# The order of work at two borders between a row projection and the next norm, in a two-block transformer kernel

## The chip, the cores and the metric

One core of a Trainium2 chip. The metric is the device time of one execution in microseconds (us), the median of several.

## The reference

Two transformer blocks in float32 on 512 tokens of width 1024. Around the change it computes

```python
# first block
mixed = jnp.concatenate([attn_out, conv_out], axis=-1) @ w_out          # 1024 -> 1024
h = h + rms_norm(mixed, mix_post_g)
hn = rms_norm(h, ffn_pre_g)
ff = (jax.nn.silu(hn @ w_gate) * (hn @ w_up)) @ w_down                  # 1024 -> 2816 -> 1024
h = h + rms_norm(ff, ffn_post_g)
# second block
xn = rms_norm_2(h, norm1_g)
proj = xn @ w_in                                                        # c_kv and q_idx first here ("ci")
...
h = h + merged @ w_o
hn = rms_norm_2(h, norm2_g)
h = h + peer(hn, ...)
```

## The kernel before

Every float32 product is split in three matmuls: high by high, high by low, low by high. Weights come in units of 128x1024; ScalarE casts a unit to its high part (WH), GpSimd or VectorE subtracts to get its low part (WL), and there are three slots for each (NR = NW = 3): a unit is cast when the unit three before it is done, which TensorE signals as it begins the one after that. w_out and w_down make token tiles of 128 rows by 512 columns, in two halves of columns; the second half's last two units run tile by tile (`rows_tail`), so that tiles end one after the other. ScalarE and VectorE then take each tile through the post norm, the residual sum and the pre norm (`rows_and_norm`, one such function on each of the two), and TensorE transposes the scaled rows (`turned`, two tiles at a time), whose high and low parts (XH, XL) feed the next projection. Border n = 1 lies behind w_out (w_gate, w_up follow, in `by_halves`), n = 2 behind w_down (the unit group "ci" follows, in `natural`), n = 3 behind w_o. The low parts of the second and third unit behind a border are VectorE's (`NORM_LOWS`), after the first half of the XL's.

Of the kernel before, what the change touches and what calls it, by code (L numbers as in the profile page):

```python
# [18 lines left out]
NT = T // P  # L19
D = 1024  # L20
KD = D // P
# [115 lines left out]
def block_pair_kernel(nc, A, onehot_rows, inv_freq, out):  # L137

    ctx = ExitStack()
    with ctx:  # L140
# [5 lines left out]
        def s(name):  # L146
            if name not in sems:
                sems[name] = ctx.enter_context(nc.semaphore(name))
            return sems[name]
# [18 lines left out]
        def frees(key):  # L168
            return s(f"free{number[key] % 8}")
# [198 lines left out]
        def tiles_of(half):  # L368
            return (2 * half, 2 * half + 1)
# [81 lines left out]
        def _(pe):  # L451
# [57 lines left out]
            def turned(n, half):  # L509

                for t in tiles_of(half):
                    pe.wait_ge(s("rows_scaled"), n * NT + t + 1)
                for pair in range(KD // 2):
                    out = take("xt", n, half, pair)
                    for j in range(2):
                        for i, t in enumerate(tiles_of(half)):
                            at, c = (2 * j + i) * P, 2 * pair + j
                            mm = pe.transpose(out[:, at:at + P], yN[:, t, c * P:(c + 1) * P], ident[:, :])
                    full(mm, "xt", n, half, pair)

            def by_halves(n, keys, between=None):

                outs = {}

                def part(i, half):
                    unit_key, key = keys[i]
                    if half == 0:
                        outs[i] = take(*key)
                    wh, wl = unit_views(unit_key)
                    tok = half_of_tokens(half)  # L530
                    for k in range(KD):
                        if k % 2 == 0:
                            wait_read(pe, ("xt", n, half, k // 2))
                        mm = split(outs[i][:, tok], wh[:, k, :], wl[:, k, :], XH[:, k, tok], XL[:, k, tok], k == 0,
                                   k == KD - 1, begins=k == 0 and half == min(i, 1))
                    if half == 1:
                        full(mm, *key)

                turned(n, 0)
                if between:  # L540
                    between()
                for i in range(len(keys)):
                    part(i, 0)
                    if i == (0 if n else 1):
                        turned(n, 1)
                for i in range(len(keys)):
                    part(i, 1)

            def rows_part(name, h, i, outs, xs, last, made, tokens=range(NT), begins=True, ready=None):
# [3 lines left out]
                for t in tokens:  # L553
# [9 lines left out]
                    if i == last:  # L563
                        full(mm, *made, h, t)

            def rows_tail(name, outs, xs, last, made):

                for t in range(NT):
                    rows_part(name, 1, last - 1, outs, xs, last, made, (t,), t == 0)
                    rows_part(name, 1, last, outs, xs, last, made, (t,), t == NT - 1)  # L570

            def rows_of(name, made, xs, last, first=0, outs=None, ready=None):

                outs = outs or {}
                for i in range(first, last + 1):
                    rows_part(name, 0, i, outs, xs, last, made, ready=ready)
                outs = {}
                for i in range(last - 1):
                    rows_part(name, 1, i, outs, xs, last, made)
                rows_tail(name, outs, xs, last, made)  # L580

            def prepare():
                pe.wait_ge(s("ident_made"), 2)
# [124 lines left out]
            def natural(name, between):  # L708

                def part(j, tokens, begins=True):  # L710
                    wh, wl = unit_views((name, j))
                    for t in tokens:
                        tok = slice(t * P, (t + 1) * P)
                        if name == "ci" and t % 2 == 0:
                            wait_read(pe, ("xt", 2, t // 2, j))
                        for i in range(2):
                            k = 2 * j + i
                            mm = split(outs[t][:, :], XH[:, k, tok], XL[:, k, tok], wh[:, i, :], wl[:, i, :], k == 0,
                                       k == KD - 1, begins=begins and i == 0 and t == tokens[0])
                        if j == 3:  # L720
                            full(mm, name, t)

                if name == "ci":
                    turned(2, 0)
                    outs = [take(name, t) for t in tiles_of(0)]
                    part(0, tiles_of(0))
                    turned(2, 1)
                    part(1, tiles_of(0), False)
                    outs += [take(name, t) for t in tiles_of(1)]
                    part(2, tiles_of(0), False)  # L730
                    part(0, tiles_of(1), False)
                    part(1, tiles_of(1))
                    part(2, tiles_of(1))
                    part(3, range(NT))
                    return
                outs = [take(name, t) for t in range(NT)]
                for j in range(4):
                    part(j, range(NT))
                    if j in between:
                        index_scores(between[j])  # L740
# [436 lines left out]
        def _(act):  # L1177
# [3 lines left out]
            def cast_to(key_or_u, ahead=2):  # L1181

                u1 = key_or_u if type(key_or_u) is int else unit_at[key_or_u] + ahead
                while cast[0] <= min(u1, len(units) - 1):
                    u = cast[0]
                    k, n, parts = units[u]
                    arrived[u % NR] += 16 * len(parts)
                    act.wait_ge(s(f"w_landed{u % NR}"), arrived[u % NR])
                    if u >= NW:
                        act.wait_ge(s("w_begun"), u - NW + 2)  # L1190
                    act.activation(WH[:, u % NW, 0:k * n], wraw[:, u % NR, 0:k * n], ACT.Copy).then_inc(s("w_hi"), 1)  # L1191
                    cast[0] += 1
# [142 lines left out]
            def rows_and_norm(name, j, last, gain):  # L1335

                n = j + 1
                root_table()
                if j < 2:
                    cast_to((name, 0, last), 1)  # L1340
                    for t in range(NT):
                        row_square(j, 0, t)
                cast_to((name, 1, last), 1)
                for t in range(NT):
                    if j < 2:
                        row_square(j, 1, t)
                        row_root(j, t)
                    if t:
                        norm_root(n, t - 1)
                cast_to((name, 1, last), 2)  # L1350
                high_half(n, 0, gain, range(KD // 2))
                norm_root(n, NT - 1)
                high_half(n, 0, gain, range(KD // 2, KD))
                cast_to((name, 1, last), 3)
                if n == 3:
                    for q in range(4):
                        src = wait_full(act, ("sk", q))
                        act.activation(skT[:, 4 * q:4 * q + 4, :].rearrange("p a b -> p (a b)"), src[:, :],
                                       ACT.Copy).then_inc(frees(("sk", q)), 1)
                high_half(n, 1, gain)  # L1360
# [303 lines left out]
        def _(dve):  # L1664
# [51 lines left out]
            def rows_and_norm(j, gain):  # L1716

                n = j + 1
                if j < 2:
                    dve.wait_ge(s("post_row_landed"), 16 * (j + 1))  # L1720
                    for t in range(NT):
                        gained(j, 0, t)
                    dve.tensor_scalar(half_mean, half_sum, 1.0 / D, EPS, ALU.mult, ALU.add).then_inc(s("half_means"), 1)
                else:
                    for t in range(NT):
                        add_directly(0, t)
                for t in range(NT):
                    if j < 2:
                        gained(j, 1, t)
                        add_rows(j, t)  # L1730
                    else:
                        add_directly(1, t)
                    if t:
                        scale_rows(n, t - 1)
                low_half(n, 0, gain, range(KD // 2))
                scale_rows(n, NT - 1)
                low_half(n, 0, gain, range(KD // 2, KD))
                for j in range(2):
                    low(NORM_LOWS[2 * (n - 1) + j + 1], s("w_norm"))
                low_half(n, 1, gain)  # L1740
# [720 lines left out]
```

## Time and profile before

| what | value |
|---|---|
| median of 3 runs | 2152.76 us (2151.41 to 2159.43) |
| the profiled execution's own time, and its span | 2153.32 us, 2151.4 us |
| TensorE matmuls busy (PE) | 2117.8 us, 98% |
| TensorE weight loads (PEld) | 1835.9 us, 85% |
| VectorE (DVE), ScalarE (ACT), GpSimd (POOL) busy | 67%, 40%, 49% |
| chain that ended last: PE's share | 86% |
| granted TensorE clock, mean | 0.997 |
| 228 to 242 us: PE, DVE, ACT busy of 14.00 us | 10.25, 12.78, 12.14 us |
| 600 to 616 us: PE, DVE, ACT busy of 16.00 us | 13.21, 14.91, 12.40 us |
| starts of neighbouring 512-column matmuls in the w_out tail | 226.48, 226.72, 226.95 us |

Busy shares are averages over the span. What a border costs is seen in the idle time in front of TensorE's instructions there. A matmul's end is modelled; the pace is read from starts.

### The profile page before, as it was taken

The numbers are of one execution on the slowest core, as the hardware profiler recorded it, in microseconds if no ns is written. First come the engines' busy times: TensorE is split into PE (matmuls) and PEld (weight loads), VectorE is DVE, ScalarE is ACT, GpSimd is POOL, SyncE is SP. The second block draws the span as 40 slices with busy tenths as digits, with TensorE's granted clock in tenths as the row PEclk, the third lists the DMA queues.
The fourth block names the chain that finished last, engine by engine and source line by source line (L and its number), as shares of the span: only waits on it lengthen the run. The fifth ranks groups of instructions, "written<-read, shape, count | busy, mean of one in ns | idle before, by whom it ended". The sixth has DMA issues, their size and how long they took to land.

```text
span 2151.4 us, 29125 instructions
## 1 busy us (share of the span) xinstructions
PE 2117.8 (98%) x10648; PEld 1835.9 (85%) x10648; DVE 1443.6 (67%) x2713; ACT 857.9 (40%) x1306; POOL 1044.5 (49%) x573
## 2 busy tenths in 40 slices
PE   9989999999999999999999999999999999999999
PEld 7757888888877877899999999999998888888887
DVE  5973411110054995369999777787768899999997
ACT  5354522231264454253334444444443333333332
POOL 1203244443423333435466888888864445554441
PEclk9999999999999999999999999999999999999999
DMA  5202344444432222333346899998899999999996
GB/s 180 89 19 69 98 118 127 118 119 116 117 115 77 79 73 74 118 110 117 117 145 202 257 278 319 284 313 257 260 302 352 367 378 374 376 389 374 367 379 235
DMA packets 240489, 444.14 MB, mean 206 GB/s; under 512 B 102459, under 2 KB 152028, under 8 KB 240220
## 3 DMA queue, kind: packets, MB, share of 16 engines
q1 hardware_dynamic: 152060, 299.07, 41.7%
q0 software_dynamic: 55488, 134.83, 19.2%
q10 hardware_dynamic: 32800, 8.39, 1.8%
q8 instruction: 85, 1.39, 0.3%
q14 instruction: 56, 0.46, 0.1%
HBM read 397.71 MB, written 44.50 MB: 206 GB/s over the span
## 4 chain that ended last, share of the span: by engine, by line
PE 86%; DVE 7%; ACT 2%; POOL 2%; DMA 2%; issue 1%; SPq 0%; DVEq 0%; ACTq 0%; POOLq 0%
PE bank L469 27%; PE bank L473 27%; PE bank L472 27%; PE bank L951 2%; POOL gate_matrices L1151 1%; DVE m L1980 1%; DMA wraw<-in_peer_u 1%; PE bank L923 1%; DVE xn L1981 1%; PE bank L645 1%; ACT sc L1302 1%; POOL y L1160 1%; PE bank L860 0%; DVE sc L1839 0%; DVE isc L1981 0%
## 5 line engine op out<-in xcount | busy, mean ns | idle before, releaser
L1140 POOL TENSOR_TENSOR WL<-wraw,WH 128x1024 fp32r<-128x1024 f32 x171 | 437.0, 2559 | 720.3 <-ACT WH L1191 720.3
L1191 ACT ACTIVATE WH<-wraw 128x1024 fp32r<-128x1024 f32 x411 | 434.9, 1060 | 625.3 <-PE bank L469 369.8
L469 PE MATMUL bank<-XH,WH 128*128 128x384 f32 (+2 forms) x1864 | 667.6, 358 | 6.9 <-DVE XL L1695 3.6
L473 PE MATMUL bank<-XH,WL 128*128 128x384 f32 (+2 forms) x1864 | 656.7, 352 | 0.0
L472 PE MATMUL bank<-XL,WH 128*128 128x384 f32 (+2 forms) x1864 | 656.5, 352 | 0.0
L469 PEld LDWEIGHTS bank<-XH,WH 128*128 128x128 f32 x1864 | 350.6, 188 | 39.3 <-issue 6.3
L472 PEld LDWEIGHTS bank<-XL,WH 128*128 128x128 f32 x1864 | 350.8, 188 | 28.8 <-issue 0.7
L473 PEld LDWEIGHTS bank<-XH,WL 128*128 128x128 f32 x1864 | 350.4, 188 | 28.8
L2298 DVE TENSOR_TENSOR WL<-wraw,WH 128x1024 fp32r<-128x1024 f32 x240 | 292.9, 1221 | 79.7 <-ACT WH L1191 79.1
L469 PE MATMUL bank<-WH,GH 128*128 128x512 f32 x768 | 298.9, 389 | 0.0
L472 PE MATMUL bank<-WL,GH 128*128 128x512 f32 x768 | 298.8, 389 | 0.0
L473 PE MATMUL bank<-WH,GL 128*128 128x512 f32 x768 | 298.8, 389 | 0.0
L1160 POOL DMA_INDIRECT y<-in_peer_v,gidx x128 | 199.1, 1555 | 203.7 <-DVE hN L2317 187.5
L1151 POOL DMA_INDIRECT gate_matrices<-scat_gate,scat_at x128 | 243.1, 1899 | 42.6 <-issue 37.8
L1160 POOL DMA_INDIRECT y<-in_peer_u_rows,gidx x128 | 160.8, 1256 | 106.6 <-DVE gdot L2309 74.7
L2309 DVE CUSTOM_DVE_ANT_0 y<-y,x_nat 128x1024 f32<-128x1024 f32 x128 | 155.9, 1222 | 79.1 <-DMA y<-in_peer_u_rows,gidx 78.8
L469 PEld LDWEIGHTS bank<-WH,GH 128*128 128x128 f32 x768 | 144.1, 188 | 30.1 <-issue 0.3
L472 PEld LDWEIGHTS bank<-WL,GH 128*128 128x128 f32 x768 | 144.1, 188 | 30.0
L473 PEld LDWEIGHTS bank<-WH,GL 128*128 128x128 f32 x768 | 144.1, 188 | 29.9
L2317 DVE SCALAR_TENSOR_TENSOR hN<-y,gdot,hN 128x1024 f32<-128x1024 f32 x128 | 163.7, 1279 | 3.0
L1905 DVE TENSOR_TENSOR y<-bank,y 128x512 f32<-128x512 f32 x22 | 15.2, 692 | 208.2 <-PE bank L473 208.2
L1589 ACT ACTIVATE ac<-bank 128x384 f32<-128x384 f32 x122 | 59.7, 490 | 231.4 <-PE bank L473 231.3
(313 smaller groups left out, 2562.7 us busy)
## 6 DMA issues: line engine op xcount, KB each, us to landing
wraw<-in_peer_u SPq DMA_DIRECT2D x128, 512.0 KB, 4.9
wraw<-in_peer_v SPq DMA_DIRECT2D x128, 512.0 KB, 7.5
activations<-ac SPq DMA_DIRECT2D x122, 192.0 KB, 3.7
ar<-activations SPq DMA_DIRECT2D x122, 192.0 KB, 4.9
gr<-gate_matrices SPq DMA_DIRECT2D x124, 128.0 KB, 6.3
wraw<-in_w_gate SPq DMA_DIRECT2D x22, 512.0 KB, 3.8
wraw<-in_w_up SPq DMA_DIRECT2D x22, 512.0 KB, 3.7
wraw<-in_w_down SPq DMA_DIRECT2D x22, 512.0 KB, 3.6
```

What stands on the lines that cost most here:

```text
L469: mm = pe.matmul(out, wh, xh, start=first, stop=False)
L472: pe.matmul(out, wh, xl, start=False, stop=False)
L473: return pe.matmul(out, wl, xh, start=False, stop=last)
L951: mm = pe.matmul(out[:, r * P:(r + 1) * P], hots[:, q, 1, r, :], hots[:, q, 0, r, :], start=True, stop=True)
L1140: pool.tensor_tensor(WL[:, u % NW, 0:m], wraw[:, u % NR, 0:m], WH[:, u % NW, 0:m].bitcast(F32), ALU.subtract).then_inc(s("w_lo"), 1)
L1151: pool.indirect_dma_start(out=gate_cells[:, :], out_offset=bass.IndirectOffsetOnAxis(ap=scat_at[:, k:k + 1], axis=0), in_=scat_gate[:, k:k ...
L1160: pool.indirect_dma_start(out=gathered[:, row % NGATHER, :], out_offset=None, in_=(u_rows if row < HS else v_rows)[:, :], in_offset=bass.I ...
L1191: act.activation(WH[:, u % NW, 0:k * n], wraw[:, u % NR, 0:k * n], ACT.Copy).then_inc(s("w_hi"), 1)
L1589: act.activation(ac[:, x % NAC, :] if x < SENT else kept[:, x - SENT, :], src[:, 0:TD], ACT.Gelu_apprx_tanh).then_inc(frees(("a", x)), 1)
L2298: dve.tensor_tensor(WL[:, u % NW, 0:k * n], wraw[:, u % NR, 0:k * n], WH[:, u % NW, 0:k * n].bitcast(F32), ALU.subtract).then_inc(made, 1)
L2309: dve.tensor_tensor_reduce(out=at, in0=at, in1=x_nat[:, :], scale=1.0, scalar=0.0, op0=ALU.mult, op1=ALU.add, accum_out=gdot[:, row:row + ...
L2317: dve.scalar_tensor_tensor(out=hN[:, NTD, :], in0=at, scalar=gdot[:, row - HS:row - HS + 1], in1=hN[:, NTD, :], op0=ALU.mult, op1=ALU.add) ...
```

## The change

At n = 1 and 2, `rows_and_turns` takes the last three units of the second column half tile by tile, and transposes tiles 0 and 1 in front of the last tile's last unit. The second turn (tiles 2 and 3) comes one part of the next projection later. ScalarE and VectorE finish the norm of tiles 0 and 1 without waiting for the next tile's squares, cast the first unit of the next matrix after tile 1's norm instead of before the squares, and do the first half of XH and XL between tiles 2 and 3. n = 3 keeps its order.

```diff
@@ by_halves (TensorE)
-                turned(n, 0)
+                if n != 1:
+                    turned(n, 0)
...
-                    if i == (0 if n else 1):
+                    if i == (0 if n == 3 else 1):
                         turned(n, 1)
...
+            def rows_and_turns(name, outs, xs, last, made):
+
+                for t in range(NT):
+                    for i in range(last - 2, last + 1):
+                        if t == NT - 1 and i == last:
+                            turned(made[1] + 1, 0)
+                        rows_part(name, 1, i, outs, xs, last, made, (t,), t == (0 if i == last - 2 else NT - 1))
+
@@ rows_of (TensorE)
-                for i in range(last - 1):
+                turning = made[1] < 2
+                for i in range(last - 2 if turning else last - 1):
                     rows_part(name, 1, i, outs, xs, last, made)
-                rows_tail(name, outs, xs, last, made)
+                (rows_and_turns if turning else rows_tail)(name, outs, xs, last, made)
@@ natural (TensorE)
                 if name == "ci":
-                    turned(2, 0)
                     outs = [take(name, t) for t in tiles_of(0)]
                     part(0, tiles_of(0))
+                    part(1, tiles_of(0), False)
                     turned(2, 1)
-                    part(1, tiles_of(0), False)
@@ rows_and_norm (ScalarE); the else branch keeps the old order
-                cast_to((name, 1, last), 1)
...
+                if j < 2:
+                    cast_to((name, 1, last), 0)
+                    for t in range(NT):
                         row_square(j, 1, t)
                         row_root(j, t)
+                        if t < 2:
+                            norm_root(n, t)
+                        if t == 1:
+                            cast_to((name, 1, last), 1)
+                        if t == 2:
+                            high_half(n, 0, gain, range(KD // 2))
+                    norm_root(n, 2)
+                    cast_to((name, 1, last), 2)
+                    high_half(n, 0, gain, range(KD // 2, KD))
+                    norm_root(n, NT - 1)
@@ rows_and_norm (VectorE); the else branch keeps the old order
+                if j < 2:
+                    for t in range(NT):
                         gained(j, 1, t)
                         add_rows(j, t)
+                        if t < 2:
+                            scale_rows(n, t)
+                        if t == 2:
+                            low_half(n, 0, gain, range(KD // 2))
+                    scale_rows(n, 2)
+                    low_half(n, 0, gain, range(KD // 2, KD))
+                    scale_rows(n, NT - 1)
```

## Rows read from the trace of the kernel before

**Rows 1.** Timeline, w_out border, TensorE: start, duration, instruction, idle before and releaser
```profile
228.46 1.94 PE L518 MATMUL bank<-ident,y 128*128 128x128 f32 x16 [1.11 <-DVE y L1687]
...
232.50 0.35 PE L469 MATMUL bank<-XH,WH 128*128 128x256 f32 x1 [2.10 <-DVE XL L1695]
...
235.36 0.39 PE L469 MATMUL bank<-XH,WH 128*128 128x256 f32 x1 [1.20 <-DVE XL L1695]
```

**Rows 2.** Timeline, w_out border: first cast of the next matrix, low parts of weights
```profile
216.48 1.06 ACT L1191 ACTIVATE WH<-wraw 128x1024 fp32r<-128x1024 f32 x1 [4.39 <-PE bank L469]
...
217.62 2.39 POOL L1140 TENSOR_TENSOR WL<-wraw,WH 128x1024 fp32r<-128x1024 f32 x1 [3.05 <-ACT WH L1191]
...
236.00 2.35 DVE L2298 TENSOR_TENSOR WL<-wraw,WH 128x1024 fp32r<-128x1024 f32 x2
```

**Rows 3.** Timeline, w_down border: first matmul of the next projection, low parts
```profile
604.69 0.47 PE L469 MATMUL bank<-WH,XH 128*128 128x512 f32 x1 [2.10 <-DVE XL L1695]
...
608.20 2.35 DVE L2298 TENSOR_TENSOR WL<-wraw,WH 128x1024 fp32r<-128x1024 f32 x2
```

More of the change, by code:

```diff
@@ L1342, in rows_and_norm @@
                         row_square(j, 0, t)
-                cast_to((name, 1, last), 1)
-                for t in range(NT):
-                    if j < 2:
+                if j < 2:
+                    cast_to((name, 1, last), 0)
+                    for t in range(NT):
                         row_square(j, 1, t)
                         row_root(j, t)
-                    if t:
+                        if t < 2:
[8 more added lines that the diff above has]
+                    norm_root(n, NT - 1)
+                else:
+                    cast_to((name, 1, last), 1)
+                    for t in range(1, NT):
                         norm_root(n, t - 1)
[L1350 to L1353, printed above, removed]
+                    cast_to((name, 1, last), 2)
+                    high_half(n, 0, gain, range(KD // 2))
+                    norm_root(n, NT - 1)
+                    high_half(n, 0, gain, range(KD // 2, KD))
                 cast_to((name, 1, last), 3)
@@ L1726, in rows_and_norm @@
                         add_directly(0, t)
-                for t in range(NT):
-                    if j < 2:
+                if j < 2:
+                    for t in range(NT):
                         gained(j, 1, t)
                         add_rows(j, t)
-                    else:
-                        add_directly(1, t)
[L1733 to L1737, printed above, removed]
+                        if t < 2:
[5 more added lines that the diff above has]
+                    scale_rows(n, NT - 1)
+                else:
+                    for t in range(NT):
+                        add_directly(1, t)
+                        if t:
+                            scale_rows(n, t - 1)
+                    low_half(n, 0, gain, range(KD // 2))
+                    scale_rows(n, NT - 1)
+                    low_half(n, 0, gain, range(KD // 2, KD))
                 for j in range(2):
```

## The prediction

> TensorE bounds the kernel: 98% of the span, the other engines cost time only where it waits. At the w_out border it idles 1.11 us before the first transposes, 2.10 and 1.20 us before the next projection's first matmuls [rows 1]; at the w_down border 2.10 us [rows 3] and, by the same chain, about 1.1. That is some 7.6 us, the most that the change can win.
>
> It does lift those waits: the first turned tiles are scaled while TensorE still works on tile 3. But it moves other work behind. A tail lasts 72 matmuls at 0.233 us, 16.8 us, so the w_out tail begins near 210.5. Its last unit's low part is ready at 217.62 - 3.05 = 214.57, 4.1 us later [rows 2]. Before, it was wanted 7.0 us after that begin, now 2.8: a new wait of 1.3 us at each border. With three weight slots the next matrix's first cast must now wait until tile 3 reaches the second-last unit, so ScalarE, in order, stalls until about 14.5 us into the tail instead of 6; the first low half comes 1 us late. Then VectorE scales tile 3 and only afterwards makes the low parts of the next two units [rows 2, 3]. Before, TensorE filled that time with the second turn; now it wants the second unit first. I count 5 us of waiting there at w_down, and 3.3 plus 1.8 us at w_out.
>
> Sum per border, new waits less old: w_out 1.3 + 1.0 + 5.1 - 4.4 = +3.0; w_down 1.3 + 1.0 + 5.2 - 3.5 = +4.0 (0.3 of it the old wait on the same low part). Rounded down for slack in my ScalarE order, +6 us: 2158.5 us.
>
> Strongest way to the other side: were ScalarE and VectorE to run 3 us earlier than I chain them, the second unit would be ready in time to spare most of that wait and the time would be 2149 us.
>
> Predicted 2158.5 us, range 2153 to 2163. Chances: faster by over 0.5% 0.02, within 0.5% 0.87, slower by over 0.5% 0.11.

## The result and the profile after

The changed kernel takes 2161.2 us (median of 9 executions, 2159.3 to 2167.08) where the kernel before, run beside it, takes 2153.36 us: a ratio of 1.0033, 95% interval 1.0024 to 1.0042. That is 7.1 us slower by the ratio, and the interval lies clear of 1.

| | before | after |
|---|---|---|
| profiled execution's time, span | 2153.32, 2151.4 us | 2161.2, 2159.4 us |
| PE busy | 2117.8 us | 2121.1 us |
| mean granted TensorE clock | 0.997 | 0.995 |
| w_out stretch | 247.55 - 205.29 = 42.26 us | 250.56 - 205.85 = 44.71 us |
| w_down stretch | 624.95 - 537.98 = 86.97 us | 633.73 - 540.99 = 92.74 us |

A border is measured here by a stretch between two ScalarE instructions that both kernels have: from the last square of the first column half to the first read of the next projection. The next two fences hold these landmarks, from the timeline of ScalarE, before and then after (start, duration, instruction, idle before).

```profile
205.29 0.60 ACT L1216 ACTIVATE sq<-bank 128x512 f32<-128x512 f32 x1 [0.71 <-PE bank L473]
...
247.55 0.60 ACT L1375 ACTIVATE y<-bank 128x512 f32<-128x512 f32 x1 [5.62 <-PE bank L473]
...
537.98 0.60 ACT L1216 ACTIVATE sq<-bank 128x512 f32<-128x512 f32 x1 [0.71 <-PE bank L473]
...
624.95 0.37 ACT L1400 ACTIVATE vga<-bank 128x256 f32<-128x256 f32 x1
```

```profile
205.85 0.60 ACT L1225 ACTIVATE sq<-bank 128x512 f32<-128x512 f32 x1 [0.71 <-PE bank L473]
...
250.56 0.60 ACT L1396 ACTIVATE y<-bank 128x512 f32<-128x512 f32 x1 [2.72 <-PE bank L473]
...
540.99 0.60 ACT L1225 ACTIVATE sq<-bank 128x512 f32<-128x512 f32 x1 [0.71 <-PE bank L473]
...
633.73 0.37 ACT L1421 ACTIVATE vga<-bank 128x256 f32<-128x256 f32 x1
```

The stretches grew by 2.45 and 5.77 us, 8.2 together, against 8.0 of the span. In this pair of executions the rest of the kernel is not the place of the loss.

At the w_out border of the changed kernel (timeline, all engines; answers to [rows 1, 2]):

```profile
211.60 1.06 ACT L1200 ACTIVATE WH<-wraw 128x1024 fp32r<-128x1024 f32 x1 [3.17 <-PE bank L469]
212.74 2.38 POOL L1149 TENSOR_TENSOR WL<-wraw,WH 128x1024 fp32r<-128x1024 f32 x1 [0.43 <-ACT WH L1200]
215.17 0.50 PE L469 MATMUL bank<-WH,fH 128*128 128x512 f32 x1 [1.14 <-POOL WL L1149]
...
226.85 1.06 ACT L1200 ACTIVATE WH<-wraw 128x1024 fp32r<-128x1024 f32 x1 [1.13 <-PE bank L469]
...
227.76 1.91 PE L518 MATMUL bank<-ident,y 128*128 128x128 f32 x16
227.99 2.39 POOL L1149 TENSOR_TENSOR WL<-wraw,WH 128x1024 fp32r<-128x1024 f32 x1 [12.87 <-ACT WH L1200]
229.35 2.12 DVE L1734 SCALAR_TENSOR_TENSOR hN<-y,rst,hN 128x1024 f32<-128x1024 f32 x1
...
232.40 0.36 PE L469 MATMUL bank<-XH,WH 128*128 128x256 f32 x1 [1.33 <-DVE XL L1716]
...
236.76 0.47 PE L469 MATMUL bank<-XH,WH 128*128 128x256 f32 x1 [2.69 <-DVE XL L1716]
...
238.26 2.35 DVE L2327 TENSOR_TENSOR WL<-wraw,WH 128x1024 fp32r<-128x1024 f32 x2
```

The first turn (L518) no longer waits. In its place stand the wait for the last unit's low part (1.14), for the first XL (1.33) and for the second half of XL (2.69): 5.16 us, where [rows 1] had 4.41. The clock falls behind the last of them (0.72 from 236 to 242 us, below).

At the w_down border of the changed kernel (same view; answers to [rows 3]):

```profile
589.64 0.50 PE L469 MATMUL bank<-WH,fH 128*128 128x512 f32 x1 [1.08 <-POOL WL L1149]
...
602.35 1.91 PE L518 MATMUL bank<-ident,y 128*128 128x128 f32 x16
...
605.70 0.60 ACT L1225 ACTIVATE sq<-bank 128x512 f32<-128x512 f32 x1 [0.84 <-PE bank L473]
...
606.98 0.47 PE L469 MATMUL bank<-WH,XH 128*128 128x512 f32 x1 [1.31 <-DVE XL L1716]
...
612.17 0.76 DVE L1708 TENSOR_SCALAR y<-hN,rst 128x1024 f32<-128x1024 f32 x1
612.84 2.36 DVE L2327 TENSOR_TENSOR WL<-wraw,WH 128x1024 fp32r<-128x1024 f32 x2
...
614.12 0.79 PE L469 MATMUL bank<-WH,XH 128*128 128x512 f32 x1 [4.16 <-DVE WL L2327]
614.71 0.63 PE L472 MATMUL bank<-WL,XH 128*128 128x512 f32 x1
...
616.84 0.63 PE L469 MATMUL bank<-WH,XH 128*128 128x512 f32 x1
...
617.27 0.63 PE L472 MATMUL bank<-WL,XH 128*128 128x512 f32 x1
...
619.31 1.91 PE L518 MATMUL bank<-ident,y 128*128 128x128 f32 x16
...
620.98 0.47 PE L469 MATMUL bank<-WH,XH 128*128 128x512 f32 x1
```

VectorE scales tile 3 (612.17), then makes the second unit's low part (612.84), and TensorE has waited 4.16 us for it. Then its matmuls start 0.43 us apart instead of 0.23. In the kernel before, both turns fell between tile 3's second square (599.58) and the second unit's first matmul (609.47):

```profile
599.58 0.60 ACT L1216 ACTIVATE sq<-bank 128x512 f32<-128x512 f32 x1 [0.42 <-PE bank L473]
...
600.65 1.94 PE L518 MATMUL bank<-ident,y 128*128 128x128 f32 x16 [1.11 <-DVE y L1687]
...
607.52 1.91 PE L518 MATMUL bank<-ident,y 128*128 128x128 f32 x16
...
609.47 0.50 PE L469 MATMUL bank<-WH,XH 128*128 128x512 f32 x1
```

Busy time by stretch, before and then after (window, length, busy us and instructions of PE, PEld, DVE, ACT, POOL, granted clock, DMA share, GB/s):

```profile
236.00:242.00 6.00, 6.00 (x53) 5.99 (x53) 5.58 (x11) 4.31 (x9) 0.00 (x0) 1.00 0.49 167
...
612.00:618.00 6.00, 6.00 (x28) 4.96 (x27) 5.16 (x21) 1.05 (x3) 0.00 (x0) 1.00 0.64 218
```

```profile
236.00:242.00 6.00, 5.24 (x29) 4.98 (x30) 4.58 (x8) 2.17 (x4) 0.00 (x0) 0.72 0.25 76
...
612.00:618.00 6.00, 3.88 (x9) 3.11 (x10) 3.16 (x5) 0.80 (x1) 0.00 (x0) 0.53 1.00 270
```

After the wait the granted clock is 0.53 of full, which is the 1.2 GHz level for nearly all of the window; the 12 matmuls up to the turn took 5.19 us (619.31 - 614.12).

### The profile page after: what moved, and what is told of

Same layout as the page of the kernel before. It is cut to its first block, busy times and chain, and to the rows that moved or that the text cites. A ratio compares the mean times of both kernels' runs of the same rounds, so it can differ in the third digit from the quotient of the medians.

```text
span 2159.4 us, 29125 instructions
## 1 busy us (share of the span) xinstructions
PE 2121.1 (98%) x10648; PEld 1837.6 (85%) x10648; DVE 1445.6 (67%) x2713; ACT 856.8 (40%) x1306; POOL 1027.9 (48%) x573
## 4 chain that ended last, share of the span: by engine, by line
PE 83%; DVE 7%; POOL 3%; ACT 2%; DMA 2%; issue 1%; SPq 0%; DVEq 0%; ACTq 0%; POOLq 0%
PE bank L469 26%; PE bank L473 26%; PE bank L472 26%; POOL gate_matrices L1160 2%; PE bank L960 2%; POOL y L1169 1%; DMA wraw<-in_peer_u 1%; DVE m L2009 1%; DMA y<-in_peer_u_rows,gidx 1%; PE bank L932 1%; DVE xn L2010 1%; PE bank L655 1%; ACT sc L1311 1%; PE bank L518 0%; ACT WH L1200 0%
## 5 line engine op out<-in xcount | busy, mean ns | idle before, releaser
L1169 POOL DMA_INDIRECT y<-in_peer_v,gidx x128 | 179.6, 1403 | 226.1 <-DVE hN L2346 207.1
L1160 POOL DMA_INDIRECT gate_matrices<-scat_gate,scat_at x128 | 248.1, 1938 | 40.0 <-issue 38.4
```

Source lines behind the costliest of these rows:

```text
L1160: pool.indirect_dma_start(out=gate_cells[:, :], out_offset=bass.IndirectOffsetOnAxis(ap=scat_at[:, k:k + 1], axis=0), in_=scat_gate[:, k:k ...
L1169: pool.indirect_dma_start(out=gathered[:, row % NGATHER, :], out_offset=None, in_=(u_rows if row < HS else v_rows)[:, :], in_offset=bass.I ...
```

## Experiments

Theory A: the loss comes behind tile 3, where the next matrix's second unit waits for ScalarE's and VectorE's chain and TensorE has too little work left to put in front of it. Theory B: it comes from the tail of three units in three weight slots. The stretches are read as in the table above.

**The second unit's low part by GpSimd (w_down).**

```diff
+        NORM_LOWS.remove(unit_at[("ci", 0)] + 1)
...
-                for j in range(2):
-                    low(NORM_LOWS[2 * (n - 1) + j + 1], s("w_norm"))
+                for u in [unit_at[(("wg", 0), ("ci", 0), ("wq", 0))[n - 1]] + j for j in (1, 2)]:
+                    if u in NORM_LOWS:
+                        low(u, s("w_norm"))
```

> The changed kernel, with the low part of the second unit behind w_down made by GpSimd, which is idle there, instead of by VectorE behind tile 3's scaling. Theory A (the loss comes behind tile 3: the next matrix's second unit waits for ScalarE's and VectorE's chain, and TensorE has only 2.8 us of work to put in front of it): GpSimd can begin at the end of the cast at 609.03 us and needs 2.4, so the wait of 4.16 us falls to about 1.8, the granted clock stays full there, and the w_down border gets 4 to 5 us shorter: about 2156.5 us. Theory B (the loss comes from the tail of three units in three weight slots, with its late last unit and late first cast): the low part is not what counts, within 1 us of 2161.2.

Measured: w_down stretch 89.74 us (633.47 - 543.73), 3.0 less than the changed kernel; 2158.09 us, ratio to before 1.0017 (1.0003 to 1.0030). The wait fell as expected (timeline of this kernel):

```profile
611.84 2.75 POOL L1150 TENSOR_TENSOR WL<-wraw,WH 128x1024 fp32r<-128x1024 f32 x1 [4.14 <-ACT WH L1201]
...
612.48 2.66 DVE L1709 TENSOR_SCALAR y<-hN,rst 128x1024 f32<-128x1024 f32 x1
...
614.63 0.50 PE L470 MATMUL bank<-WH,XH 128*128 128x512 f32 x1 [1.94 <-POOL WL L1150]
...
619.07 1.91 PE L519 MATMUL bank<-ident,y 128*128 128x128 f32 x16
```

So the order on VectorE does make this wait, and A stands. Of the 3.0 us, 2.2 are the shorter wait and 0.75 a shorter slow spell (the 12 matmuls took 619.07 - 614.63 = 4.44 us instead of 5.19). What is missing of the expected 4 to 5 us is the clock, which still fell, three matmuls behind the wait: at full pace the 12 take 2.9 us. VectorE's scaling took 2.66 us instead of 0.75 with GpSimd at work and ended only after GpSimd's instruction did, but no TensorE instruction waited for it here.

**The wait filled with useless transposes (w_down).** 36 transposes of the identity go into a bank that the next part clears.

```diff
+FILL = 36
...
                     part(0, tiles_of(0))
+                    outs += [take(name, t) for t in tiles_of(1)]
+                    for at in range(FILL):
+                        pe.transpose(outs[2][:, at % 4 * P:(at % 4 + 1) * P], ident[:, :], ident[:, :])
                     part(1, tiles_of(0), False)
                     turned(2, 1)
-                    outs += [take(name, t) for t in tiles_of(1)]
```

> The changed kernel, with 36 transposes of the identity (about 3.95 us, into a bank that is not yet in use) in front of the second part behind w_down, so that TensorE does useless work in the wait of 4.16 us there. If the idle time is what takes the clock down (12 matmuls at 0.43 us each instead of 0.23 in the changed kernel), the spacing goes back to 0.23 and the border gets 2.4 us shorter, about 2158.8 us. If the slow spell comes from something else there (the weight and constant loads that run at the same time), nothing changes: 2161.2 us.

Measured: w_down stretch 90.36 us (630.51 - 540.15), 2.38 less. With no idle time the matmuls kept their full pace (timeline of this kernel):

```profile
608.95 4.09 PE L739 MATMUL bank<-ident 128*128 128x128 f32 x36
...
613.25 0.50 PE L470 MATMUL bank<-WH,XH 128*128 128x512 f32 x1 [0.21 <-DVE WL L2330]
...
613.59 0.39 PE L473 MATMUL bank<-WL,XH 128*128 128x512 f32 x1
...
616.13 1.91 PE L519 MATMUL bank<-ident,y 128*128 128x128 f32 x16
```

12 matmuls in 616.13 - 613.25 = 2.88 us instead of 5.19, while the same loads ran beside them (321 GB/s in these microseconds, 292 in the changed kernel's): the idle time takes the clock down. This is one execution; in all five profiled ones whose wait at w_down was left open (1.94 to 4.16 us), the clock fell behind it. What is left, 90.36 - 86.97 = 3.4 us, is the price of the new order at full clock. The time did not follow: 2162.3 us, ratio 1.0034 (1.0022 to 1.0046). Part of that can be seen: in the second block's attention this execution lost 1.7 us to a slow clock of its own. From the first transpose of the heads (`head_transposes`) to the last of the probabilities (`turned_probs`), it took 842.1 - 728.9 = 113.2 us, and 111.5 both before (834.8 - 723.3) and in the changed kernel (843.6 - 732.1). Three of the four other runs that follow, all but the change at w_down alone, took 113.2 to 113.3 there as well. The stretch in question, here and then in the changed kernel:

```profile
812.90:824.90 12.00, 9.86 (x35) 6.82 (x36) 11.59 (x17) 3.36 (x5) 2.22 (x2) 0.86 0.20 63
```

```profile
816.10:828.10 12.00, 9.91 (x43) 7.09 (x44) 11.59 (x17) 3.08 (x5) 2.83 (x2) 1.00 0.21 62
```

The code there is the same; only its place in time differs. For effects of 2 us the stretches show more than the medians do, but each comes from one execution, and a border can differ by as much with the clock alone (see the miss below).

**The last unit's low part by VectorE (both borders).**

```diff
+        NORM_LOWS = sorted(NORM_LOWS + [unit_at[("wo", 1, 3)], unit_at[("wd", 1, KF // 2 - 1)]])
...
                 if j < 2:
+                    low((unit_at[("wo", 1, 3)], unit_at[("wd", 1, KF // 2 - 1)])[j], s("w_norm"))
                     for t in range(NT):
                         gained(j, 1, t)
...
-                for j in range(2):
-                    low(NORM_LOWS[2 * (n - 1) + j + 1], s("w_norm"))
+                for u in [unit_at[(("wg", 0), ("ci", 0), ("wq", 0))[n - 1]] + j for j in (1, 2)]:
+                    if u in NORM_LOWS:
+                        low(u, s("w_norm"))
```

> The changed kernel, with the low parts of the last units of w_out and w_down made by VectorE (1.2 us, idle then) instead of GpSimd (2.4 us). Theory A: the waits of 1.14 and 1.08 us in front of these units go, and everything behind them comes as much earlier: 2.2 us in all, about 2159.0 us; the waits behind tile 3 stay as they are. Theory B: the late last unit holds up ScalarE's chain as well, and at least 4 us come back, 2157 us or less.

Measured: stretches 43.72 and 90.63 us, 1.0 and 2.1 less than the changed kernel's; the waits of 1.14 and 1.08 are gone and the later ones stay (1.33, 2.69; 1.33, 4.12). About 1 us of the 2.1 at w_down is a shorter slow spell: 617.87 - 613.58 = 4.29 us instead of 5.19. So the waits are worth what they show, and nothing is held up further: A's 2.2 us, not B's 4. Still, about 1.1 us at each border is the longer tail's own cost, so the loss is not all behind tile 3. The time was 2162.9 us, ratio 1.0039 (1.0028 to 1.0051), again with 113.3 us in the second block's attention; the medians do not show this gain.

**The second turn back in front of the second part (both borders).**

```diff
-                    if i == (0 if n == 3 else 1):
+                    if i == (0 if n else 1):
...
-                    part(1, tiles_of(0), False)
                     turned(2, 1)
+                    part(1, tiles_of(0), False)
```

> The changed kernel, with the second turn (tiles 2 and 3) back in front of the next projection's second part at both borders. Theory A: at w_down the turn can begin when tile 3 is scaled, near 613.0 us, and the second part near 614.8, 6.2 us before the turn's end in the changed kernel less 5.1 for the slow part: about 1 us comes back, at w_out within 0.5 us of none; 2160 us. A rival C, that the second turn's new place alone is the loss, says that the border is as before: 2155 us or less.

Measured: stretches 44.51 and 90.48 us, 0.2 and 2.3 less than the changed kernel's; 2160.76 us, ratio 1.0026 (1.0014 to 1.0038). Timeline of this kernel at w_down:

```profile
612.82 3.27 PE L518 MATMUL bank<-ident,y 128*128 128x128 f32 x16 [3.06 <-DVE y L1708]
...
615.84 0.48 PE L469 MATMUL bank<-WH,XH 128*128 128x512 f32 x1
```

The turn now waits 3.06 us for tile 3's scaling, and covers the making of the low part. About 1.3 us of the 2.3 is order, where about 1 was expected. The other 1.0 is that the slow spell fell on the turn, which took 3.0 us from its start to the next matmul's instead of 1.7, and not on the 12 matmuls, which had cost 2.3 us more than at full pace. Rival C, a border as before, is out: 90.48 stands against 86.97.

**One border at a time.** In the two last runs, the change is made at one border and the other keeps the order of before (`turning = made[1] == 1`, or `== 0`, with the matching branches on each engine).

> The change at the w_down border alone; at w_out everything is as before. If the loss is local to the borders, the stretch from the last square of the first column half to the first square of the next projection lasts 92.7 us at w_down, as in the changed kernel (before: 87.0), and 42.3 us at w_out, as before (changed: 44.7); the time is 5.8 us above before, some 2160 us beside 2154.2, or 1.7 us more where the slow spell in the second block's attention comes with it. Rival: if the two borders' losses hang together (the later one is longer because the earlier one moved the loads), the w_down stretch comes out under 91 us.

Measured, w_down alone: 93.05 us at w_down, as expected, and not under 91; 2161.59 us, ratio 1.0023 (1.0012 to 1.0035), 5.0 us.

> The change at the w_out border alone; at w_down everything is as before. Local loss: 44.4 to 45.0 us at w_out, 87.0 at w_down, 2.5 us above before, some 2156.7 us beside 2154.2. Rival, that the w_out part is a gain of its own which the w_down part spoils: 42 us or less at w_out and a time under that of before.

Measured, w_out alone: 44.81 us at w_out, as expected; 2159.14 us, ratio 1.0016 (1.0004 to 1.0028), 3.4 us. Each border costs by itself, and the two ratios add up to 8.4 us, beside 7.1 for both.

A miss in both: the unchanged border was not as in the profile of before. It took 44.34 us instead of 42.26 (w_out) and 88.25 instead of 86.97 (w_down), with the same instructions and the granted clock down there too. W_down alone, at the unchanged w_out border:

```profile
228.00:250.00 22.00, 18.25 (x127) 17.34 (x126) 13.94 (x28) 12.95 (x29) 0.00 (x0) 0.84 0.15 49
```

In the profile of before the same window reads 1.00. So the old order's waits can also take the clock down, in some executions. The profile of before shows both old borders at full clock. Beside the old borders at a lowered clock, the changed ones are longer by only 0.4 us at w_out (44.71 - 44.34) and 4.5 us at w_down (92.74 - 88.25).

## Why the prediction was right in time and side, and which terms were off

**The outcome.** Forecast was a slower kernel, 2158.5 us with a range of 2153 to 2163 and a likely change within half a per cent. It is slower by 0.33% (7.1 us by the ratio), at 2161.2 us.

**The main cause.** The change takes TensorE's transposes out of the shadow of a chain that it hardly shortens. At w_down, from tile 3's second square to the first matmul of the next matrix's second unit, the chain (ScalarE's roots and cast, VectorE's scaling and low part) took 609.47 - 599.58 = 9.89 us before and takes 614.12 - 605.70 = 8.42 now. Before, TensorE did both turns and one part inside that time, now one part only. The sum over the border closes: tile 3 ends 3.1 us later (1.08 for the last unit's low part, 1.67 for the first turn in front of it, 0.4 around), the chain is 1.47 shorter, the second turn comes 1.67 behind it, and the matmuls behind the wait lose 2.3 to the halved clock: 3.1 - 1.5 + 1.7 + 2.3 = 5.6 of the 5.8 us by which the w_down border grew. (A border is taken from the last square of the first column half to ScalarE's first read of the next projection: 86.97 us before, 92.74 after.) Runs of their own moved three of these terms: about 1.1 us came back with the last unit's low part made by VectorE, about 1.3 with the second turn back in its old place, 2.4 with the wait filled so that the clock stayed full. No run moved the first turn alone; its 1.67 is read from the trace.

With useless transposes in the wait of 4.16 us the clock stayed full and the border took 90.36 us, still 3.4 longer than before. At w_out, where the clock stayed full in that execution too, the border took 44.37 us instead of 42.26. So 2.1 + 3.4 = 5.5 us are waits and moved work at full clock. In the profiled execution of the changed kernel the halved clock added 2.4 us at w_down and 0.3 at w_out, 8.2 in all. By the ratio of the times it is 7.1. That the old order loses to the clock too may be the difference: in one execution each, its unchanged border took 2.1 us more at w_out and 1.3 more at w_down. How often it does is not known. It also stays open why the medians of two runs that took 2 us or more out of the borders (the filled wait, 2162.3 us, and the last low part by VectorE, 2162.9 us) did not fall; in their profiled executions, attention code that no edit touched took 1.7 us longer.

**The old waits go (argued: 7.6 us at most to win).** The first turn's waits of 1.1 us are gone, as said. The others came back in part or in other places: at w_out 2.10 and 1.20 us before the next projection's first two parts became 1.33 and 2.69, at w_down 2.10 became 1.31, with the new 4.16 behind it.

**The late last unit (argued: 1.3 us at each border).** Measured 1.14 and 1.08. With that low part made by VectorE in 1.23 us the waits were gone and the borders 1.0 and 2.1 us shorter, the latter with a shorter slow spell in it.

**The late first cast (argued: about 14.5 us into the tail, the first part 1 us late).** The cast began at 226.85 us, 15.7 us after the tail's first matmul at 211.12, the new wait of 1.14 in it; the first part waited 1.33 and 1.31. The forecast was a third of a microsecond too low: VectorE's residual sum for tile 2 took 2.12 us instead of 1.28, beside GpSimd's subtraction for that same cast, and the first XL comes behind it on VectorE.

**The second unit's low part (argued: 5 us at w_down, 3.3 plus 1.8 at w_out).** Measured 4.16 at w_down; at w_out, in the execution with full clock, 2.69 for the second half of XL plus 1.06 for the second unit. The step was right, and 1.0 and 1.4 us too dear; which part of the chain was taken too long is not shown. With this low part made by GpSimd the wait at w_down was 1.94 us and the border 3.0 us shorter; the order on VectorE makes it. At a halved clock the 1.06 at w_out vanishes: from the end of the wait for XL to the second unit's first matmul it takes 2.82 us either way, so slow matmuls cost little there.

**The missing term.** The sum priced all matmuls at full clock. At w_down the clock fell to 0.53 behind the wait (0.43 us between matmuls instead of 0.23), 2.3 us that the forecast had not. The terms taken too high made up for it: at full clock forecast and rows differ by 3.0 - 2.1 us at w_out and 4.0 - 3.4 us at w_down. That the sum of 7.0 us lies so near the measured 7.1 is therefore partly luck; the mechanism behind 5.5 us of it was foreseen. The "rounding down by 1 us for slack" had no ground in the rows. The Trainium skill says in "TensorE: Matmul & The Clock Gate", section "HAM oscillation — how this bites in real kernels", that waits between bursts of matmuls send the array back to the half clock. For the wait of 4.16 us the traces agree, with 0.53 behind it and full pace when it was filled; behind the old order's shorter waits the clock fell in one execution and not in another.

**The strongest way to the other side** (chains 3 us earlier, 2149 us) did not come: the waits behind tile 3 were 1.0 and 1.4 us shorter than forecast, not 3. Its time was also too low: two chains that end 3 us earlier spare at most 6 us, which gives 2152.5 us.

## What to carry to other kernels

When work of the bounding engine is pulled ahead, ask what it covered: transposes that sat inside another engine's chain cost nothing there, and cost their full time (1.7 us for 16 of them here) in front of it or behind it. Write down the chain from the last tile's end to each input of the next stage, low parts of weights included, and lay TensorE's remaining work beside it; what the chain has over is idle time, whatever the order. A wait of some microseconds on TensorE should be priced with the matmuls behind it at half pace, as one outcome of two (2.3 us here). And read an unchanged stage in more than one execution before a difference of 2 us there is put down to an edit.

## What the runs showed of the hardware

- Idle time on TensorE took its clock down: behind an open wait of 4.16 us the granted clock was 0.53 in a window of 6 us and 12 matmuls took 5.19 us; with the wait filled by transposes of the identity they took 2.88 us.
- The clock is not a property of the order alone: at the unchanged w_out border, the same instructions ran at a granted clock of 1.00 in one execution and 0.84 over 22 us in another, 2.1 us apart. Unchanged attention code, 100 to 200 us behind the w_down border, took 111.5 or 113.2 us, the latter with 0.86 in 12 us.
- VectorE is held up by GpSimd in instructions that read only SBUF: the residual sum took 2.12 us beside a GpSimd subtraction and 1.28 without; the scaling 2.66 instead of 0.75, and GpSimd's own instruction 2.75 instead of 2.39. A product with one operand in PSUM kept its 0.69 us in the same stretch. The Trainium skill, "SBUF — State Buffer", section "SBUF: two separate sides", tells of a port pair that the two engines hold in turn, the other blocked meanwhile; the durations agree with that, as the residual sum ended 1.09 us and the scaling 0.55 us after the GpSimd instruction beside it.
- Handing a low part to an idle GpSimd therefore slowed VectorE beside it (0.75 to 2.66 us), but TensorE did not wait for that: of a forecast gain of 4 to 5 us 3.0 came, and the rest is the clock, which fell behind the shorter wait of 1.94 us as well.
